# Two blocks on one core: matmuls of constants in TensorE's waits of the last pairs, the last unit of w2 in two pieces, the output in two transfers

## The diff under test

TensorE gets up to four matmuls of the identity with the kept constants (128 rows, 480 columns) into bank GT, which nobody reads after: four behind the scatter in the last pair, and one ahead of the wait for the weights of the tokens and the hidden values in each of the last two pairs. The last unit of w2, 2 MB for the second half of the contraction, is loaded by two transfers, m = 2 and m = 3, with a semaphore of its own for the second. The output goes out in two transfers of 128 rows by 1024 columns where it was four of 512 columns. Three semaphores that nothing used are dropped.

```diff
+            def load_last(slot):
+                for m, done in ((2, moe_loaded[slot]), (3, last_in)):
+                    sp.dma_start(MOE_SLOTS[slot].rearrange("p (e n) -> p e n", e=2)[:, :, (m - 2) * D:(m - 1) * D],
+                                 t["w2"][NE - 2:NE, :, m * D:(m + 1) * D].rearrange("e p n -> p e n")).then_inc(done, 16)
...
                 pair, k = divmod(unit, UNITS_PAIR)
+                if unit == PAIRS * UNITS_PAIR - 1:
+                    load_last(unit % NSLOT)
+                    continue
...
             for half in range(2):
-                for n, done in ((0, out_dve), (1, out_act)):
-                    sp.wait_ge(done, half + 1)
-                    sp.dma_start(out[half * P:(half + 1) * P, n * 512:(n + 1) * 512], h[:, half, n * 512:(n + 1) * 512]
-                                 ).then_inc(out_done, 16)
-            sp.wait_ge(out_done, 64)
+                sp.wait_ge(out_dve, half + 1)
+                sp.wait_ge(out_act, half + 1)
+                sp.dma_start(out[half * P:(half + 1) * P, :], h[:, half, :]).then_inc(out_done, 16)
+            sp.wait_ge(out_done, 32)
...
-            def expert_down(a, units, halved, half, done):
+            def expert_down(a, units, halved, half, done, last_pair=False):
                 for m in range(2 * half, 2 * half + 2):
+                    if last_pair and m == 3:
+                        pe.wait_ge(last_in, 16)
...
+            def spin(n):
+                for _ in range(n):
+                    mm(ps[:, GT, 0:N_KEPT], ident, consts[:], start=True, stop=True)
...
                     if p and half == (p < PAIRS - 1):
                         pe.wait_ge(y_ready, p)
                         scatter(selwT[:, (p - 1) % 2, :], scattered)
+                        if p == PAIRS - 1:
+                            spin(4)
...
                     gather_slice(p + 2, GT)
+                else:
+                    spin(1)
                 pe.wait_ge(selw_ready, p + 1)
                 pe.wait_ge(hid_ready, p + 1)
                 turn_pair(hid_turned)
...
-                    expert_down(aT[:, p % 2, :], units, halved, half, (down_half, y_filled)[half])
+                    expert_down(aT[:, p % 2, :], units, halved, half, (down_half, y_filled)[half], p == PAIRS - 1)
```

More of the change, by code:

```diff
@@ L452, in two_blocks @@
         x_sums, w_sums, w_sums_used = sem("x_sums"), sem("w_sums"), sem("w_sums_used")
-        cc_ready, conv_in, conv_mid, cbz_ready = (sem(n) for n in ("cc_ready", "conv_in", "conv_mid", "cbz_ready"))
+        conv_mid, cbz_ready = sem("conv_mid"), sem("cbz_ready")
         sq2_ready, ms2_ready, rms2_ready, roped2, turned_q2, q2T_dve, q2T_act = (sem(n) for n in (
@@ L465, in two_blocks @@
         assigned, ranks_ready, slots_ready = sem("assigned"), sem("ranks_ready"), sem("slots_ready")
-        acc_ready, sel_ready, selw_ready = sem("acc_ready"), sem("sel_ready"), sem("selw_ready")
+        sel_ready, selw_ready = sem("sel_ready"), sem("selw_ready")
         gathered, xg_ready = sem("gathered"), sem("xg_ready")
@@ L472, in two_blocks @@
         over_slot, over_loaded = sem("over_slot"), sem("over_loaded")
+        last_in = sem("last_in")
         SEL_FIRST, SCATTERED_FIRST = PAIRS // 2 + 1, PAIRS + 1
```

## The computation

```python
def hier_moe(u, w_group, w_router, w1, w3, w2):
    ...                     # a group by argmax, in it the top 2 of 8 experts, softmax weights
    def expert_block(args):
        xb, e = args
        return (jax.nn.silu(xb @ w1[e]) * (xb @ w3[e])) @ w2[e]   # 1024 -> 512 -> 1024
    ...                     # each row times its weight, added to its token

def second_block(...):
    ...
    h = h + mixer_block(rmsnorm(h, norm1_g[l]), ...)
    h = h + hier_moe(rmsnorm(h, norm2_g[l]), ...)
    return h
```

## Baseline

| | |
|---|---|
| time, median of 3 | 1593.4 us (1592.73 to 1596.62) |
| profiled execution: its own time, its span | 1600.05 us, 1598.3 us |
| TensorE matmuls busy | 1230.1 us (77%) |
| DMA queue of the weights | 500.00 MB, 77.1% of 16 engines' span |
| chain that ended last | PE 58%, DMA 38%, DVE 3% |
| mean granted clock of TensorE | 0.884 |

### Profiler output for the unedited kernel

One profiled execution on the slowest core, in us unless ns is written; L12 is line 12 of the kernel. 1 busy time (PEld: TensorE's weight loads), 2 busy tenths in 40 slices (PEclk: granted clock), 3 DMA queues, 4 the chain that ended last, 5 costly groups with the idle time before them and its releaser, 6 DMA issues.

```text
span 1598.3 us, 16137 instructions
## 1 busy us (share of the span) xinstructions
PE 1230.1 (77%) x6729; PEld 658.9 (41%) x6729; DVE 432.5 (27%) x1021; ACT 218.9 (14%) x527; POOL 18.3 (1%) x30
## 2 busy tenths in 40 slices
PE   8999999999999999996546557556466466475565
PEld 4665788854488744542212222122122122122121
DVE  3344233383155566331110111111111111111011
ACT  2334323211022100210000000000000000000000
POOL 2000000000000000100000000000000000000000
PEclk9999999999999999998878878778778778788788
DMA  9441077413542357799999999999999999999996
GB/s 295 147 170 54 22 279 262 157 53 112 204 151 80 139 200 273 301 426 427 427 429 428 427 428 428 427 428 427 427 429 427 428 427 427 429 428 427 429 424 260
DMA packets 91394, 501.80 MB, mean 314 GB/s; under 512 B 6669, under 2 KB 34689, under 8 KB 65216
## 3 DMA queue, kind: packets, MB, share of 16 engines
q1 hardware_dynamic: 90560, 500.00, 77.1%
q0 software_dynamic: 768, 0.85, 0.3%
HBM read 499.78 MB, written 1.05 MB: 313 GB/s over the span
## 4 chain that ended last, share of the span: by engine, by line
PE 58%; DMA 38%; DVE 3%; ACT 1%; issue 1%; SPq 0%; ACTq 0%; DVEq 0%
DMA arena<-in_w 37%; PE ps L1348 9%; PE ps L1029 8%; PE ps L709 7%; PE ps L1224 6%; PE ps L704 5%; PE ps L1368 4%; PE ps L1081 3%; PE ps L1331 2%; PE ps L1377 2%; PE ps L888 2%; PE ps L1276 2%; PE ps L1044 1%; DVE moe_turned L2227 1%; PE ps L1359 1%
## 5 line engine op out<-in xcount | busy, mean ns | idle before, releaser
L1348 PE MATMUL ps<-arena,hT 128*32 128x512 f32 x2048 | 287.8, 725 | 324.4 <-DMA arena<-in_w 320.5
L1348 PEld LDWEIGHTS ps<-arena,hT 128*32 128x32 f32 x2048 | 79.9, 131 | 531.0 <-issue 531.0
L2225 DVE TENSOR_TENSOR moe_hid<-moe_hid,ps 64x512 f32<-64x512 f32 x32 | 22.1, 690 | 552.2 <-ACT moe_hid L2574 552.2
L1029 PE MATMUL ps<-hT,arena 128*128 128x256 f32 x640 | 138.3, 379 | 0.0
L1368 PE MATMUL ps<-arena,moe_turned 128*32 128x512 f32 x1024 | 117.8, 601 | 25.1 <-DVE moe_turned L2227 25.1
L1029 PEld LDWEIGHTS ps<-hT,arena 128*128 128x128 f32 x640 | 121.7, 190 | 16.3
L2574 ACT ACTIVATE moe_hid<-ps 64x512 f32<-64x512 f32 x32 | 18.8, 588 | 741.7 <-PE ps L1348 741.7
L709 PE MATMUL ps<-hT,arena 128*128 128x256 f32 x512 | 115.6, 384 | 0.1
L709 PEld LDWEIGHTS ps<-hT,arena 128*128 128x128 f32 x512 | 98.1, 193 | 15.4 <-issue 2.3
L704 PE MATMUL ps<-arena,hT 128*128 128x512 f32 x192 | 84.1, 595 | 0.0
L1224 PE MATMUL ps<-arena 128*128 128x512 f32 x176 | 77.0, 593 | 0.0
(11 more groups left out here) (406 smaller groups left out, 1106.4 us busy)
## 6 DMA issues: line engine op xcount, KB each, us to landing
arena<-in_w SPq DMA_DIRECT2D x192, 2048.0 KB, 39.1
arena<-in_w_in SPq DMA_DIRECT2D x18, 2048.0 KB, 8.3
arena<-in_w_up SPq DMA_DIRECT2D x22, 1024.0 KB, 7.3
arena<-in_w_down SPq DMA_DIRECT2D x5, 2048.0 KB, 12.3
arena<-in_w_out SPq DMA_DIRECT2D x2, 2048.0 KB, 14.3
arena<-in_w_conv_out SPq DMA_DIRECT2D x2, 2048.0 KB, 7.8
arena<-in_w_attn_out SPq DMA_DIRECT2D x2, 2048.0 KB, 7.9
arena<-in_w_o SPq DMA_DIRECT2D x2, 2048.0 KB, 8.1
```

The costliest lines, as they stand in the source:

```text
L1029: last = mm(ps[:, 2 * s + a, g * S:(g + 1) * S], up[:, c, g, a * P:(a + 1) * P], hT[:, c, :], start=(c == 0), stop=(c == KC - 1))
L1348: last = mm(ps[k * CAP:(k + 1) * CAP, UP, :], x[:, c, (k % 2) * CAP:(k % 2 + 1) * CAP], w[:, at:at + DE], start=(c == 0), stop=(c == KC - 1))
```

## Timing with the edit

Change in run time: -0.27%.

The kernel after takes 1593.24 us, the median of 20 runs (1589.25 to 1596.34). Twenty runs of the kernel before, timed beside it, have a median of 1598.65 us (1592.56 to 1602.96); of the three known ahead two lie near its fast end (1592.73 and 1593.4), the third at 1596.62. The ratio after to before is 0.9973, interval 0.9963 to 0.9984: 0.27% faster, or 4.3 us of 1598.65, with 2.6 to 5.9 us as bounds; the two medians themselves lie 5.4 us apart.

The account below looks back on a forecast made before the run. The prediction took the kernel to be bound by expert weights arriving and, after the last wait for them, by TensorE's chain of work. Sum: 1593.4 - 3.0 (clock) - 0.4 (output) = 1590.0 us, range 1587.8 to 1594.0.

Parts of the forecast that it names:

- the landing of the last weights: Last unit of w2: transfers drained until about 1583 before the change; the sped-up matmuls were to come at about 1584.
- the first term of the sum: The time of the kernel before, taken as 1593.4 us, from which the savings were subtracted.
- The two savings in the sum: Last pair and output: 3.0 us counted for TensorE's clock holding, 0.4 us for two output transfers instead of four.
- The clock saves 2.7 us in the second half and 1.3 in the down product: Last pair: if TensorE's clock holds, these two products together save 4.0 us, all on the path to the end.
- 3.0 of these 4.0 us count: Last pair: only 3.0 us counted, since the gap lies close to the length at which the clock fell.
- One multiplication of the constants costs 0.4 us, so four leave a gap of 2.8 us: Behind the last pair's scatter: four take 1.6 us, shrinking the 4.41 us gap to about 2.8, like one that kept the clock.
- The single matmul in the wait for the hidden values costs nothing: A fifth multiplication of the constants goes into the wait for the hidden values, 1.5 us long, and costs nothing.
- The two pieces of w2 matter little, perhaps nothing: Last unit of w2: splitting its load mainly keeps its landing from becoming the new wait; no saving counted.
- The output saves 0.4 us: Output: with two transfers the last leaves up to 0.9 us earlier, but the same 1 MB must flow; 0.4 us counted.
- The way to a slower time: Last pair: clock falls anyway, 4 KB rows make the last piece a 2 us wait; about 1595 us; chance of slower 0.06.
- A change of less than 0.3% had been called the likeliest: Whole kernel: chances given were 0.70 for within 0.3%, 0.24 for faster by over 0.3%, 0.06 for slower.

## Afterwards

### Why the prediction was right in its mechanism, and which of its steps missed

The main cause is TensorE's clock in the last pair. Before, the engine waited 4.41 us for weights, the granted clock fell from 1.00 to 0.50 (2.4 to 1.2 GHz), and the 32 matmuls of the second half of `expert_up` took 6.38 us; with constants multiplied in the wait it stayed at 1.00 and they took 3.64. With all matmuls of the constants taken out again, and all else kept, they took 6.58 us, and from the start of the pair's first product (the first half of `expert_up`) to the end of the kernel (the stretch below) it was 32.76 us, against 32.94 before and 28.38 with the whole change.

What failed are the cost of one multiplication of the constants (0.4 us forecast, 0.8 to 0.9 measured), the landing of the last weights, which was read as earlier than it is, and the first term of the sum, 1593.4 us, where the kernel before has 1598.65. The two savings in the sum, 3.0 and 0.4 us, were a little small: 3.73 and 0.82 us in the traces.

**The clock saves 2.7 us in the second half and 1.3 in the down product (the multiplication by w2).** Right in mechanism, and the first size was exact (2.74). The down product gave 0.99: 1.30 less 0.31 for a wait on the last piece of w2.

**3.0 of these 4.0 us count, as the clock may not hold in every execution.** The caution was sound in kind and somewhat too large for this pair of traces, where 3.73 us came. With all four matmuls behind the scatter the second half took 3.64 us in four traces of four; without any it took 5.34 to 6.58 in three of three. With the single matmul ahead of it the down product ran at full clock in four traces of five, without it in none of three (4.94 to 5.12 us). The timed gain was 0.27%, 4.3 us of 1598.65 (bounds 2.6 and 5.9), where 3.4 us were forecast.

**One multiplication of the constants costs 0.4 us, so four leave a gap of 2.8 us.** This step failed. The trace lists the four as eight matmuls of 480 columns that took 3.49 us, so one costs 0.87 us; two took 1.88 us and a single one 1.07, so each further one adds 0.81. I had taken the scatter's eight listed matmuls, 0.25 us each, for eight multiplications of the program; they are four, since a float32 multiplication is listed twice. The Trainium skill, "FP8 and Floating Point Precision", section TensorE Precision Notes, says that true FP32 makes four passes through the array; by it, 480 columns four times at 2.4 GHz would be 0.80 us, an estimate, and the 0.81 us that each further one adds agrees. The miss mattered for the reason, not for the sum: the gap left was 0.99 us, not 2.8. When two multiplications were tried, which left a gap of 2.60 us, the clock was lost and the second half took 5.15 us. The comparison that a gap of 2.96 us had been harmless was no safe ground; had the cost been as small as I took it, the gain could not have been relied on.

**The single matmul in the wait for the hidden values costs nothing.** Right, but its worth was not named: with the four kept and this one dropped, the down product took 5.12 us and the stretch 29.74 us for 28.38.

**The two pieces of w2 matter little, perhaps nothing.** Too low. The forecast took the transfers to end near 1583 in the trace of before, 17.6 us after the pair's first product started, and the sped-up product to come 1 us behind them. But a window after that, some bytes were still moving (last column but one: DMA share):

```profile
1584.00:1585.00 1.00, 0.25 (x3) 0.11 (x1) 0.69 (x1) 0.00 (x0) 0.00 (x0) 0.65 0.02 8
```

In the two traces in which TensorE waits for them, the last weights are there 19.65 us (unit whole) and 19.78 us (in pieces) after the pair's first product starts. With the unit whole, the sped-up product waited 0.84 us for it in its middle; in pieces it waits 0.3 us for the last quarter, and the stretch is 0.80 us shorter (28.38 for 29.18). Without the pieces that much of the clock's gain would have been given back. Before the change this landing was no wait at all, so without the clock the pieces are worth nothing: with pieces and output but no matmuls of constants the stretch was 0.18 us shorter, 0.53 gained at the output and 0.30 lost in the two products, which took 6.58 and 5.04 us for 6.38 and 4.94.

**The output saves 0.4 us.** Low: from the last copy to the end it took 4.78 and 4.84 us with four transfers, and 3.96 to 4.27 with two, in six traces.

**The way to a slower time, a clock that falls all the same and a late last piece.** The wait on the last piece came, but as 0.3 us and not 2, and the clock held.

**The time itself.** 1590.0 us was forecast and 1593.24 measured. The difference from before was forecast close (0.21% for 0.27%); the level was not, as it rested on three runs of the kernel before (1593.4) whose median over twenty is 1598.65. A change of less than 0.3% had been called the likeliest, and it came; but the gain is clear of noise, and a forecast of 3.4 us should have said that it is a gain.

What stays open: by time alone the parts can't be ranked. The intervals with the four only (0.9959 to 0.9986), with the single one only (0.9968 to 0.9997) and without either (0.9965 to 1.0006) overlap with each other and with that of the whole change (0.9963 to 0.9984). With two multiplications for four the trace shows the clock lost, and yet the ten runs gave the same time, 1593.67 us. So how often the clock holds over many executions is not known, with four or with two; the separate roles rest on one trace each, and on the pattern over all eight.

### What to carry to other kernels

Where TensorE's last products follow a wait for weights, look at the granted clock in those very stretches: here 4.0 us of a tail of 33 us were lost by matmuls at half clock, and work thrown into the waits won 3.7 of them back in the trace. Such filler must be costed by its own row and should end ahead of the release: 3.49 us fitted a wait of 4.4, but in one execution, where the product before it was slow, it held up the next by about 0.6 us. Once the chain behind the last load is faster, ask what lands next; splitting the last load so that its matmuls can start on the first piece was worth 0.8 us then and nothing that shows without it.

### What the runs showed of the hardware that was not expected

The clock's fall did not follow the length of the last gap. It stayed at 1.00 through a gap of 2.96 us before the change; it fell after one of 2.52 us in another execution, when the matmuls were already running again (0.83 in the first whole microsecond of it, 0.50 in the next), here with the kernel that has the constants' matmuls alone (last column but two: granted clock):

```profile
1563.00:1565.00 2.00, 0.07 (x4) 0.00 (x0) 1.67 (x5) 0.00 (x0) 0.00 (x0) 1.00 0.97 406
1565.00:1566.00 1.00, 0.40 (x4) 0.19 (x8) 0.00 (x0) 0.00 (x0) 0.00 (x0) 1.00 1.02 426
1566.00:1567.00 1.00, 1.00 (x12) 0.31 (x8) 0.00 (x0) 0.00 (x0) 0.00 (x0) 0.83 1.04 434
1567.00:1568.00 1.00, 1.00 (x9) 0.33 (x5) 0.00 (x0) 0.00 (x0) 0.00 (x0) 0.50 1.04 434
```

In that execution it fell again at about 1583.7, although since the second half no idle time of TensorE was longer than 0.8 us; the matmuls in between were a multiplication of the constants and the small ones that turn the hidden values:

```profile
1582.00:1583.00 1.00, 0.40 (x4) 0.26 (x3) 0.56 (x1) 0.00 (x0) 0.00 (x0) 1.00 0.43 180
1583.00:1584.00 1.00, 0.82 (x8) 0.29 (x12) 0.13 (x1) 0.00 (x0) 0.00 (x0) 0.87 0.06 25
1584.00:1585.00 1.00, 1.00 (x8) 0.21 (x4) 0.00 (x0) 0.00 (x0) 0.00 (x0) 0.50 0.04 16
```

The Trainium skill, "TensorE: Matmul & The Clock Gate", section Part 1: The HAM clock gate, states that the clock gate's observation runs freely and does not start anew with the kernel, so that the same kernel varies from run to run; these traces agree, as two kernels that differ only in the output transfers, which come later, show the first product of the last pair at 3.64 us in one execution and at 5.34 in the other. A filler in the wait is therefore a better chance and no guarantee.

The last transfers end unevenly. At full flow the 16 engines move some 420 GB/s; over the last 3 us or so of the weights the DMA share is about 0.5 and the rate 180 to 250 GB/s, and where TensorE waits for them, the last weights are there 19.7 us after the pair's first product starts. Which engines are late, and why, was not tried.
